# A hybrid state-space and attention layer on eight cores: taps, skips, gate weights and maxima moved between engines and in time

**Profiler page.** One profiled execution on the slowest core, in us unless ns is written; L12 is line 12 of the kernel. 1 busy time (PEld: TensorE's weight loads), 2 busy tenths in 40 slices (PEclk: granted clock), 3 DMA queues, 4 the chain that ended last, 5 costly groups with the idle time before them and its releaser, 6 DMA issues. The chain is left out here.

```text
span 454.8 us, 5947 instructions; the slowest of 8 cores (448.1 to 454.8 us)
## 1 busy us (share of the span) xinstructions
PE 412.7 (91%) x2112; PEld 286.1 (63%) x2112; DVE 350.9 (77%) x569; ACT 239.0 (53%) x420; POOL 112.4 (25%) x138
## 2 busy tenths in 40 slices
PE   0999999899799998988989998999999986889994
PEld 0778677678688887866864456556668673344441
DVE  1825989799844969887697997959988998979542
ACT  3647857466776463332163528694331589587211
POOL 0003313610533334147766111000000041220000
PEclk9999999999999999999999999999999998689998
DMA  7996657385878431205002359420352407800151
GB/s 175 298 334 229 214 186 218 105 286 175 235 227 257 164 138 48 93 0 178 9 0 96 110 132 119 151 60 0 112 102 44 103 28 225 257 0 1 49 183 48
DMA packets 29685, 61.25 MB, mean 135 GB/s; under 512 B 14840, under 2 KB 16664, under 8 KB 28248
## 3 DMA queue, kind: packets, MB, share of 16 engines
q1 hardware_dynamic: 29656, 60.87, 46.1%
HBM read 55.10 MB, written 4.59 MB: 131 GB/s over the span
## 5 line engine op out<-in xcount | busy, mean ns | idle before, releaser
L925 PE MATMUL all_acc<-past_w_hi,past_x_hi 128*128 128x512 f32 x176 | 72.3, 411 | 12.4 <-DVE past_w_lo L778 11.8
L582 DVE TENSOR_TENSOR past_x_lo<-all_weights,past_x_hi 128x1024 fp32r<-128x1024 f32 x32 | 41.2, 1291 | 42.3 <-ACT past_x_hi L447 42.0
L287 PE MATMUL all_acc<-all_weights 128*128 128x512 f16 x312 | 69.2, 379 | 0.0
L925 PE MATMUL all_acc<-past_w_hi,past_x_lo 128*128 128x512 f32 x176 | 69.2, 393 | 0.0
L925 PE MATMUL all_acc<-past_w_lo,past_x_hi 128*128 128x512 f32 x176 | 69.1, 392 | 0.0
L447 ACT CAST past_x_hi<-all_weights 128x1024 fp32r<-128x1024 f32 x32 | 33.4, 1044 | 50.4 <-PE all_acc L925 21.6
L287 PEld LDWEIGHTS all_acc<-all_weights 128*128 128x128 f16 x312 | 30.1, 99 | 35.7 <-issue 1.1
L250 ACT ACTIVATE all_weights<-all_weights,all_gain_scaled 128x256 f16<-128x256 f32 x56 | 25.5, 500 | 44.1 <-DVE all_weights L258 27.5
L925 PEld LDWEIGHTS all_acc<-past_w_hi,past_x_hi 128*128 128x128 f32 x176 | 33.5, 190 | 19.9 <-issue 12.8
L454 ACT ACTIVATE all_weights<-all_weights 128x1024 f32<-128x1024 f32 x32 | 33.7, 1052 | 8.7 <-DMA all_weights<-in_x_tok 8.6
L925 PEld LDWEIGHTS all_acc<-past_w_hi,past_x_lo 128*128 128x128 f32 x176 | 33.3, 189 | 7.3
(11 more groups left out here) (326 smaller groups left out, 817.9 us busy)
## 6 DMA issues: line engine op xcount, KB each, us to landing
all_weights<-in_x_t SPq DMA_DIRECT2D x32, 512.0 KB, 6.3
all_weights<-in_x_tok SPq DMA_DIRECT2D x32, 512.0 KB, 5.3
all_weights<-in_w SPq DMA_DIRECT2D x7, 1024.0 KB, 7.5
all_weights<-in_w_out SPq DMA_DIRECT2D x1, 2560.0 KB, 14.0
past_u<-in_w SPq DMA_DIRECT2D x4, 512.0 KB, 10.1
own_cos<-in_x_tok SPq DMA_DIRECT2D x4, 512.0 KB, 10.3
out<-own_sin SPq DMA_DIRECT2D x8, 256.0 KB, 2.2
all_weights<-in_w_out SPq DMA_DIRECT2D x1, 1536.0 KB, 8.2
```

Of the source, the lines that this page charges most:

```text
L287: last = nc.tensor.matmul(out, w[:, k, c0:c0 + P], x[:, k, :], start=m == 0, stop=m == last_step)
L582: nc.vector.tensor_tensor(x_lo[:, t % 3], raw[t % 3], x_hi[:, t % 3], SUB).then_inc(lo_ready, 1)
L925: last = nc.tensor.matmul(acc[t % 3], x[:, t % 3, k, :], w[:, k, :], start=m == 0, stop=m == len(steps) - 1)
```

**Starting point.**

| what | before |
|---|---|
| three runs | 456.62, 458.88, 473.36 us (median 458.88) |
| the profiled execution | 456.63 us |
| its span on the slowest core (core 1) | 454.8 us (all cores 448.1 to 454.8) |
| busy PE, DVE, ACT, POOL | 412.7, 350.9, 239.0, 112.4 us |

**Computes.**

```python
z = _rmsnorm(h, norm_g) @ w_in
u, g_ssm, q, k, v, g_attn = split(z)
# state-space branch: 32 groups of 16 channels, 64 complex states each
s = scan(A, B u);  y = Re(C s) + d_skip * u
y = gelu(y);  y = y * sigmoid(y @ glu_w + glu_b);  y_ssm = y * silu(g_ssm)
# attention branch: window of 2 chunks of 64, a sink and a relative bias for each head
y_attn = softmax_with_sink(q k / 8 + bias) v * silu(g_attn)
h = h + concat(y_ssm, y_attn) @ w_out
return _rmsnorm(h, final_norm_g)
```

**Modification.** ScalarE copies the taps out of y_ps in place of VectorE, and GpSimd adds the skips. glu_w gets a buffer of its own (5 rows in place of 6 in the room of ca, with one row of slack in place of two), is loaded before the bias, squared by ScalarE in two parts before the last drive copy, spread between outputs(0) and outputs(1), and scaled by VectorE before finish_state(5). TensorE does turns 3 and 4 ahead of project(13), ScalarE the last drive copy ahead of move(13). On VectorE the maxima of v, of attention gates 0 and 1 and the second half of the ssm gates move in among the scans, those of y 0 and 1 behind the last scan; pt copy 2 moves ahead of the reduction of the bounds.

```diff
     def square_weights(self, act, weights, rows, col, loaded, squared):
...
-        if k >= 2:
-            act.wait_ge(self.w_lo_ready, before + k - 1)
-        self.nc.scalar.activation(hi[:, k, :], raw[:, k + 2, :], ...
+        if k >= slack:
+            act.wait_ge(self.w_lo_ready, before + k - slack + 1)
+        self.nc.scalar.activation(hi[:, k, :], raw[:, k + slack, :], ...
...
-            glu_parts = after_ca[:, 0:6 * D_SSM].rearrange("p (k m) -> p k m", m=D_SSM)
+            glu_parts = sb("glu_parts", [P, 5, D_SSM])
...
     # sync
                 sp.dma_start(mask[:, :], i["mask"]).then_inc(mask_loaded, 16)
+                sp.dma_start(glu_parts[:, 1:, :], i["glu_w"]).then_inc(glu_loaded, 16)
...
                     if q == 2:
                         load_y(2)
-                        sp.wait_ge(y_done, 4)
-                        sp.dma_start(glu_parts[:, 2:, :], i["glu_w"]).then_inc(glu_loaded, 16)
                 load_y(3)
                 sp.wait_ge(proj_done, len(uses))
                 sp.dma_start(w_out_parts[:, 2 + early_rows:, :], ...).then_inc(w_out_loaded, 16)
+                sp.wait_ge(y_done, 4)
                 sp.dma_start(fg, ...).then_inc(fg_loaded, 16)
...
     # tensor
                 drive_quarter(3)
-                project(13)
                 turn(3)
                 turn(4)
+                project(13)
                 outputs(0)
+                pe.wait_ge(moved, 14)
+                self.spread_weights(pe, glu_weights, 2, 3, glu_top_ps)
                 outputs(1)
...
                 pe.wait_ge(top_ready, 1)
+                pe.wait_ge(self.w_scale_ready, 1)
...
                 pe.wait_ge(last_gate, 1)
-                self.spread_weights(pe, glu_weights, 1, 2, glu_top_ps)
...
     # scalar
                 move(11)
+                move_taps(range(0, 2))
                 self.piece_hi(act, 7)
                 move(12)
                 move_drive(2)
+                move_taps(range(2, GROUPS // 4))
                 self.square_weights(act, out_weights, slice(0, early_rows), 0, w_out_early, 0)
+                self.square_weights(act, glu_weights, slice(0, 2), 0, glu_loaded, 0)
+                self.square_weights(act, glu_weights, slice(2, 4), 1, glu_loaded, 2)
+                move_drive(3)
                 move(13)
-                move_drive(3)
...
                     gelu(c)
-                self.square_weights(act, glu_weights, slice(0, 4), 0, glu_loaded)
...
     # vector
                 scan_quarter(0)
-                move_taps(range(0, 2))
                 self.piece_lo(v, 7)
                 finish_state(1)
-                move_taps(range(2, 4))
-                add_skips(0)
-                move_taps(range(4, 8))
-                add_skips(1)
                 scan_quarter(2)
                 v.wait_ge(moved, 11)
                 measure_gate(slice(0, 2))
+                measure_gate(slice(2, 4))
                 finish_state(3)
                 scan_quarter(4)
-                measure_gate(slice(2, 4))
+                v.wait_ge(v_shifted, 48)
+                c.link(nc.vector.tensor_reduce(bound[:, 0:1], self.v ..., AX, ALU.max, ...))
+                for n in range(2):
+                    measure_attn_gate(n)
+                self.scale_weights(v, c, glu_weights, 0, glu_top_ps)
                 finish_state(5)
                 scan_quarter(6)
+                measure_y(0)
+                measure_y(1)
...
                 soften(1)
                 inverse(0)
-                v.wait_ge(v_shifted, 48)
-                c.link(nc.vector.tensor_reduce(bound[:, 0:1], self.v ..., AX, ALU.max, ...))
                 add_bias(2)
...
                 move_weights(0)
-                measure_y(0)
                 inverse(3)
-                for q in range(1, 4):
+                for q in range(2, 4):
                     measure_y(q)
...
-                for n in range(3):
-                    measure_attn_gate(n)
+                measure_attn_gate(2)
+                move_weights(2)
                 v.wait_ge(all_ready, 1)
...
                 self.power_and_scale(c, ..., y_scale_ready)
-                move_weights(2)
-                self.scale_weights(v, c, glu_weights, 0, glu_top_ps)
...
     # gpsimd, behind the memset of the Toeplitz matrix
+                for x in range(2):
+                    gs = slice(x * GROUPS // 2, (x + 1) * GROUPS // 2)
+                    g.wait_ge(taps_moved, (x + 1) * GROUPS // 8)
+                    nc.gpsimd.tensor_tensor(taps[:, gs, 0:GROUP], taps[:, gs, 0:GROUP], skip_eye[:, gs, :], ADD).then_inc(taps_ready, 1)
                 norm(0)
```

More of the change, by code:

```diff
@@ L1020, in power_and_scale, with square_weights @@
         nc.vector.reciprocal(t[3], t[4]).then_inc(done, 1)
-    def square_weights(self, act, weights, rows, col, loaded):
-        raw, _, _, energy, _ = weights
+    def square_weights(self, act, weights, rows, col, loaded, squared):
+        raw, _, _, energy, _, slack = weights
         act.wait_ge(loaded, 16)
         if col > 0:
-            act.wait_ge(self.w_squared, col + 1)
+            act.wait_ge(self.w_squared, squared)
         n = (rows.stop - rows.start) * raw.shape[2] // 2
-        unused = raw[:, 0:2, :].rearrange("p k m -> p (k m)")[:, 0:n].bitcast(BF16)
-        self.nc.scalar.activation(unused, raw[:, rows.start + 2:rows.stop + 2, :].rearrange("p k m -> p (k m)"), ACT.Square,
+        unused = raw[:, 0:slack, :].rearrange("p k m -> p (k m)")[:, 0:n].bitcast(BF16)
+        self.nc.scalar.activation(unused, raw[:, rows.start + slack:rows.stop + slack, :].rearrange("p k m -> p (k m)"), ACT.Square,
                                   accum_out=energy[:, col:col + 1]).then_inc(self.w_squared, 1)
@@ L1051, in weights_hi @@
     def weights_hi(self, act, weights, nth, k, before):
-        raw, hi, _, _, top = weights
+        raw, hi, _, _, top, slack = weights
         act.wait_ge(self.w_scale_ready, nth + 1)
-        if k >= 2:
-            act.wait_ge(self.w_lo_ready, before + k - 1)
-        self.nc.scalar.activation(hi[:, k, :], raw[:, k + 2, :], ACT.Identity, scale=top[:, 3:4]).then_inc(self.w_hi_ready, 1)
+        if k >= slack:
+            act.wait_ge(self.w_lo_ready, before + k - slack + 1)
+        self.nc.scalar.activation(hi[:, k, :], raw[:, k + slack, :], ACT.Identity, scale=top[:, 3:4]).then_inc(self.w_hi_ready, 1)
     def weights_lo(self, v, weights, nth, k, before):
-        raw, hi, lo, _, top = weights
+        raw, hi, lo, _, top, slack = weights
         v.wait_ge(self.w_scale_ready, nth + 1)
         v.wait_ge(self.w_hi_ready, before + k + 1)
-        if k >= 2:
-            v.wait_ge(self.w_lo_ready, before + k - 1)
-        self.nc.vector.scalar_tensor_tensor(out=lo[:, k, :], in0=raw[:, k + 2, :], scalar=top[:, 3:4], in1=hi[:, k, :],
+        if k >= slack:
+            v.wait_ge(self.w_lo_ready, before + k - slack + 1)
+        self.nc.vector.scalar_tensor_tensor(out=lo[:, k, :], in0=raw[:, k + slack, :], scalar=top[:, 3:4], in1=hi[:, k, :],
                                             op0=MUL, op1=SUB).then_inc(self.w_lo_ready, 1)
@@ L1147, in own_tokens @@
             w_hi, w_lo = halves(w_out_parts, D)
-            g_energy, g_top, w_energy, w_top = sb("g_energy", [P, 1]), sb("g_top", [P, 6]), sb("w_energy", [P, 3]), sb("w_top", [P, 6])
-            glu_weights = (glu_parts, glu_hi, glu_lo, g_energy, g_top)
-            out_weights = (w_out_parts, w_hi, w_lo, w_energy, w_top)
+            g_energy, g_top, w_energy, w_top = sb("g_energy", [P, 2]), sb("g_top", [P, 6]), sb("w_energy", [P, 3]), sb("w_top", [P, 6])
+            glu_weights = (glu_parts, glu_hi, glu_lo, g_energy, g_top, 1)
+            out_weights = (w_out_parts, w_hi, w_lo, w_energy, w_top, 2)
             early_rows = 2 * SLOT // D - 2
@@ L1171, in own_tokens @@
             top_ps = j_ps[:, 1, 0:1]
-            bound_ps, glu_top_ps = acc[:, 1, 0:3 * P], acc[:, 0, 0:1]
+            bound_ps, glu_top_ps = acc[:, 1, 0:3 * P], acc[:, 1, 0:1]
             attn_bound_ps, out_top_ps = acc[:, 1, 3 * P:4 * P], y_ps[:, 1, 0:1]
@@ L1492, in _ @@
                 pe.wait_ge(gated, 2)
-                self.spread_weights(pe, out_weights, 3, 4, out_top_ps)
+                self.spread_weights(pe, out_weights, 3, 5, out_top_ps)
                 for mo in range(2, 4):
@@ L1550, in sines, with move_taps @@
                     nc.scalar.activation(sin[:, :, :], sin[:, :, :], ACT.Sin, scale=6.2831845).then_inc(trig, 1)
+                def move_taps(ns):
+                    if ns[0] == 0:
+                        act.wait_ge(tz_zeroed, 1)
+                    for n in ns:
+                        act.wait_ge(taps_done, n + 1)
+                        nc.scalar.copy(taps[:, 4 * n:4 * n + 4, :], y_ps[0:GROUP, n % 2, :].rearrange("p (g x) -> p g x", x=P)).then_inc(
+                            taps_moved, 1)
                 def move_in(n):
@@ L1586, in _ @@
                 move_drive(2)
```

(24 more changed lines are left out.)

**After the run.** Run time went up by 0.66%.

The changed kernel takes 461.11 us (median of 8 runs, lowest 459.39); the kernel before takes 457.32 us (8 runs). The ratio is 1.0066, with a 95% interval of 1.0041 to 1.0092: slower by 0.7%. In some executions, two of the eight on either side here, the cores of one die or of both were disturbed and ran at a lower clock; they are in the medians, but not in the ratios or averages, and where too few others were left a comparison has no interval and its trace is read on the undisturbed cores.

A forecast was written before the change was run, and what follows sets the result against it. TensorE was taken to set the pace to about 350 us, w_out's load the late stretch: 457 us less 3.5, plus about half a microsecond for the glu weights' room, gave 454 us, range 449 to 458.5.

The forecast's parts named there:

- TensorE sets the pace to about 350 us, and what is taken from VectorE there turns into waiting: Up to about 350 us: nearly all of the 6.3 us taken from VectorE becomes a longer wait at 349 us.
- The y maxima push the first bias addition back by 1.4 us: Behind the last scan, on the path: the two maxima of y delay the first bias addition by 1.4 us.
- At the last y copy I expect the new kernel 1.0 us behind: At the last y copy: 1.0 us behind, with the v maximum moved away and ScalarE's exponents filling the rest.
- w_out is issued about 3.5 us earlier, since glu_w is out of the way: Second part of w_out: no longer behind the glu weights' load at the last y stores, issued about 3.5 us earlier net.
- the sum: Whole kernel: 457 us less 3.5 is 453.5, plus about half a microsecond for the glu weights' room: 454 us.
- The tighter room of the glu weights costs half a microsecond: Glu weights' buffer: each half waits for the one before, adding about half a microsecond to the total.
- VectorE's stretch behind the last y copy gets shorter: Between 375 and 385 us: VectorE loses one 1.2 us and several small steps, ScalarE a 1.9 us square.
- the forecast 2.2 us: Gates behind the last y copy: they end about 2.2 us earlier, no longer than the squares allow.

**Why the prediction was wrong.**

It said 454 us, 449 to 458.5, faster than before by about 3 us; measured were 461.11 us against 457.32 in the medians and a ratio of 1.0066 (1.0041 to 1.0092) over the undisturbed runs. The main cause of the slowdown is the place of two reductions: the maxima of y 0 and 1, 1.4 us on VectorE, between the last scan and the first bias addition. With these two alone put back the changed kernel took 457.3 us on average against 457.1 for the kernel before on the same chip (ratio 1.0014, 0.9983 to 1.0045); the slowdown is gone, within what was measured. In the kernel before with nothing but these two moved the mean core took 454.8 us, against 452.0 on the same chip.

- **TensorE sets the pace to about 350 us, and what is taken from VectorE there turns into waiting: right.** With the taps and skips alone moved, VectorE waited 6.16 us for a turn in place of 0.25, and the first bias addition came 0.4 us earlier. It waited there one quarter of the scan earlier than forecast; at the turn that starts at 348 to 349 us the wait stayed at 1.29 us.
- **The y maxima push the first bias addition back by 1.4 us: right.** It came 48.3 us behind the last ca addition in place of 46.9 us, on every core.
- **"At the last y copy I expect the new kernel 1.0 us behind": this is the step that failed.** It was 1.4 us behind on two cores and 3.0 to 4.7 us on six. The forecast took 0.4 us off the 1.4, because the maximum of v no longer stands in this stretch; that gave nothing back, for with the maxima of y put back, and that of v still away, the copy came at 62.3 us, as before. And it put the clock at nothing. TensorE, which until then had hardly paused, stood idle for 1.51 us before the second group of scores, and its granted clock fell on six of eight cores, from 1.00 to an average of 0.65 and 0.66 over two stretches of 5 us on core 0: for a part of them it was at the lower of its two levels, 2.4 and 1.2 GHz. The scores took 2.98 us in place of 1.71, the half projection 4.76 us in place of 2.76. Softmax, the y copy and all behind them wait for exactly these matmuls. With two matmuls on constants in the gap, and the maxima left in place, the clock stayed at 1.00 on all six undisturbed cores and the copy came 1.4 us late, no more. The Trainium skill (TensorE: Matmul & The Clock Gate, section "What's actually happening") has the clock go between these two states by how busy TensorE has been recently; the trace agrees, with 2.98 us for the scores behind 1.51 us of idle time and 1.71 us with the gap filled. I had read the wait as 1.4 us of time and not as a gap in TensorE's work.
- **w_out is issued about 3.5 us earlier, since glu_w is out of the way: too large.** Its issue came 6.1 to 6.2 us behind the last y copy in place of 6.9 to 8.5 us, a gain of 0.8 to 2.4 us, and the late y copy took that back. The scale of w_out, which the sum had 3.5 us earlier, came 0.4 us later on average (89.5 us behind the start of the last ca addition in place of 89.1), and with the maxima of y put back 2.2 us earlier (86.9). With the glu weights' part alone the kernel gained nothing (ratio 1.0006, 0.9963 to 1.0049); the load was issued 6.1 us behind the y copy there too, but the tighter room, the next point, held ScalarE. And on four of the eight cores of the kernel before ScalarE did not wait for that load at all.
- **The tighter room of the glu weights costs half a microsecond: mis-sized.** With the glu weights' part alone the big w_out square started 5.4 us behind the first low half of y in place of 3.5, and the attention output's gates 8.3 us in place of 7.3 to 7.4: 2.0 us on ScalarE and 1.0 us on VectorE.
- **VectorE's stretch behind the last y copy gets shorter: right.** From the y copy to the first low half of y it took 11.9 us in place of 15.4 to 16.1 us. With the glu weights' part alone it took 15.2 to 16.3 us, and with the maxima of y put back into it still 12.0 us, so these maxima had cost nothing there. In the kernel before TensorE waited 3.26 us in this stretch for the square of glu_w, with the glu weights' part alone 3.89 us for pt copy 2 in its place, and with both out of the way 0.93 us. So the early square and the pt copy moved ahead work together; what the two attention gates' maxima add was not tried. With the maxima of y put back the attention output's gates started 82.7 us behind the start of the last ca addition in place of 85.0 to 85.7, near the forecast 2.2 us; in the changed kernel the late y copy made that 83.9 us on two cores, 85.6 on four and 87.2 on two.
- **The sum is a sum for one core, and the time is that of the slowest.** With the y maxima put back the mean core took 450.2 us, 1.5 us less than before, and the slowest core of a run 455.5 us, against 455.3. In its trace the slowest core waits 3.5 us for w_out, which landed 14.9 us after its issue, while its neighbour in the pair had it in 10.0 us. The Trainium skill (HBM Reference, "Specifications (TRN2)") says that the two cores of a pair share one memory's bandwidth; the landing times of cores 0 and 1 (10.5 and 14.3 us) and 3 and 2 (10.0 and 14.9 us) agree with that, though no run here took one core's traffic away to show it.

**What to carry to other kernels.**

Before work is moved to another place on an engine, ask whether that place lies between an event and the engine that waits for it: the room among the scans was free here (the last scan started at 44.1 us with and without the change), the room behind the last of them cost 1.4 us at once. If the waiting engine is TensorE in an unbroken run of matmuls, price the clock too; here 1.5 us of idle time cost another 1.6 to 3.3 us on three of four cores. When two engines hold up a third at the same place, look at both: with the square of glu_w alone out of the way TensorE waited as long for a copy on VectorE. And when a change shortens the average core but not the slowest, look at what the slowest waits for before more is shaved from the engines.

**What I had not expected of the hardware.**

- A single idle stretch of 1.51 us, with 0.29 us of idle time shortly before it, was enough for the clock to fall on 12 of 16 cores (the changed kernel and the one with the y maxima moved alone). On the other four it stayed at 1.00; core 2 of the changed kernel is one of them and shows the same 1.51 us. In the kernel before it fell in this stretch on none of eight cores, and in the one with the maxima put back on none of eight. So the same gap lowers the clock on some cores and not on others that run the same program. Nor is every gap of this size enough: the kernel before has one of 1.41 us some 16 us later, and on all eight cores the clock was 1.00 in the two stretches of 4 us from 370 to 378 us, which hold it.
- The two cores of a pair are often far apart in one load of 2,560 KB: 10.7 and 14.0 us to landing on cores 0 and 1, 13.7 and 10.1 us on cores 2 and 3 in the kernel before; 11.6 and 14.2 us, 10.0 and 11.7 us with the change; 10.5 and 14.3 us, 14.9 and 10.0 us with the y maxima put back. On cores 4 to 7 they were 10.4, 13.6, 14.3 and 10.3 us in the kernel before. The slowest core of each of the first and the last of these kernels (1 and 2) is one with a late load.
